# Gate chain of the gated linear attention moved to the projections' slots, and part of the grouped queries' preparation moved behind them

## The diff under test

The gate chain of step n + 1 moves from slots c to c + 6 to slots w to w + 6, eight slots earlier. Its last product, of the keys (`gcu_t` on GpSimd), gets a name of its own, `gcu_p`, and stands in slot w + 8. The transposes `gtr` move from w to w + 6 and the chunk scores `gsc` from w + 6 to w + 7, where they share PSUM bank 5 with the chain. Branch B's two query projections of a step move from w + 2 and w + 4 to w + 9 and w + 12. In the grouped half the two small products `n2a` and `n2b` move from w + 2 and w + 4 to w + 8 and w + 10, and the two halves of the next projection `n1` stand in slots w + 11 and w + 12 in place of the first units from w - 1 on; `n2b_o` stands three slots after its product instead of four. Since a step's chain now runs before the transposes and scores of the step ahead, the two semaphores that count them get new values, from `gpe_at` and `gdv_at`; the other hunks of the diff, left out here, put these in.

```diff
--- before.py
+++ after.py
@@ -451,8 +451,8 @@
     norm_k = 11 <= n < 15
     if norm_k:
         parts(2, "n1", n - 11)
-    elif 15 <= n < 31:
-        parts(2, "n1", n - 11)
+    elif n == 15:
+        parts(2, "n1", 4)
     if i < 4:
         parts(2, "gp", h, i, 2)
         if i < 3:
@@ -501,7 +501,7 @@
             put(s + 2, "n2a_x", *args)
         if kind == "n2b":
             put(s + 2, "n2b_s", *args)
-            put(s + 4, "n2b_o", *args)
+            put(s + 3, "n2b_o", *args)
         if kind == "gg":
             for k in range(6):
                 put(s + 2 + k, f"gg_{k}", *args)
@@ -510,35 +510,40 @@
 
         if n:
             put(w, "got", n - 1)
-        put(w, "gtr", n)
-        put(w + 1, "gtr_e", n)
-        put(w + 6, "gsc", n)
-        put(w + 7, "gsc_e", n)
+        if n < 31:
+            put(w, "gsp", n + 1)
+            put(w + 1, "gsp_x", n + 1)
+            put(w + 2, "gsp_l", n + 1)
+            put(w + 3, "gcu", n + 1)
+            put(w + 4, "gcu_q", n + 1)
+            put(w + 5, "gcu_d", n + 1)
+            put(w + 5, "gcu_k", n + 1)
+            put(w + 6, "gcu_t", n + 1)
+        put(w + 6, "gtr", n)
+        put(w + 7, "gtr_e", n)
+        put(w + 7, "gsc", n)
+        put(w + 8, "gsc_e", n)
+        if n < 31:
+            put(w + 8, "gcu_p", n + 1)
         for q in range(4):
             put(c + 2 * q, "gkv", n, q)
             put(c + 2 * q, "gst", n, q)
             put(c + 2 * q + 1, "gin", n, q)
             if (n % 4, q) != (3, 3):
                 put(c + 2 * q + 1, "gsb", n, q)
-        if n < 31:
-            put(c, "gsp", n + 1)
-            put(c + 1, "gsp_x", n + 1)
-            put(c + 2, "gsp_l", n + 1)
-            put(c + 3, "gcu", n + 1)
-            put(c + 4, "gcu_q", n + 1)
-            put(c + 5, "gcu_d", n + 1)
-            put(c + 5, "gcu_k", n + 1)
-            put(c + 6, "gcu_t", n + 1)
         fin = (n // 8, 8 - n % 8) if n % 8 >= 5 else (n // 8 - 1, 0) if n % 8 == 0 and n else None
         if fin:
             put(w + 1, "gfs", *fin)
         units = projections(n)
         if n < 15:
-            project(w + 2, ("q", 2 * n + 2, 0, True), 5)
-            project(w + 4, ("q", 2 * n + 3, 0, True), 5)
+            project(w + 9, ("q", 2 * n + 2, 0, True), 5)
+            project(w + 12, ("q", 2 * n + 3, 0, True), 5)
         elif n < 31:
-            project(w + 2, ("n2a", n - 11, 0, True), 5)
-            project(w + 4, ("n2b", n - 11, 0, True), 5)
+            project(w + 8, ("n2a", n - 11, 0, True), 5)
+            project(w + 10, ("n2b", n - 11, 0, True), 5)
+        if 15 <= n < 30:
+            project(w + 11, ("n1", n - 10, 0, False), 5)
+            project(w + 12, ("n1", n - 10, 1, True), 5)
         bank = 6
         for u, it in enumerate(units):
             s = w - 1 + (u * 9 // len(units) if len(units) > 9 else u)
@@ -580,7 +585,7 @@
     for tb in range(NB):
         ahead += [("k", 0, tb, 0, True), ("v", 0, tb, 0, True)]
     ahead += [("q", 0, 0, True), ("q", 1, 0, True)]
-    first = {5: ("gsp", 0), 6: ("gsp_x", 0), 7: ("gsp_l", 0), 8: ("gcu", 0), 9: ("gcu_q", 0), 10: ("gcu_d", 0), 11: ("gcu_k", 0), 12: ("gcu_t", 0)}
+    first = {5: ("gsp", 0), 6: ("gsp_x", 0), 7: ("gsp_l", 0), 8: ("gcu", 0), 9: ("gcu_q", 0), 10: ("gcu_d", 0), 11: ("gcu_k", 0), 12: ("gcu_t", 0), 13: ("gcu_p", 0)}
     for n, it in enumerate(ahead):
         yield (it[0],) + it[1:-2] + (-1, True, banks[n % 6])
         if n:
@@ -611,6 +616,20 @@
         return blk // 8, blk % 8 // 2, blk % 2
     n = (blk - 32) // 2
     return n, n % 4, blk % 2
+
+
+def gpe_at(n, x):
+
+    if x in (SP, CU):
+        return 4 * n - 2 + x if n else x
+    return 4 * n + 2 + x if n < 31 else 4 * n + x
+
+
+def gdv_at(n, x):
+
+    if x <= MK:
+        return 8 * n - 3 + x if n else x
+    return 8 * n + 5 + x if n < 31 else 8 * n + x
 
 
 def step_of(n):
@@ -871,15 +890,15 @@
             for q in range(4):
                 ins = e.transpose(ps[5].bitcast(BF16)[:, TT(q)], t.kt[:, TT(q)], ident)
             ins.then_inc(s.gpe.h, 1)
-            free[5] = (s.gdv.h, s.gdv.at(8 * n + KC, l))
+            free[5] = (s.gdv.h, s.gdv.at(gdv_at(n, KC), l))
         elif kind == "gsc":
             n = a[0]
             take(5)
-            e.wait_ge(s.gdv.h, s.gdv.at(8 * n + QT, l))
+            e.wait_ge(s.gdv.h, s.gdv.at(gdv_at(n, QT), l))
             for q in range(4):
                 ins = e.matmul(ps[5][:, TT(q)], t.kt[:, TT(q)], t.qt[n % 2][:, TT(q)], start=True, stop=True)
             ins.then_inc(s.gpe.h, 1)
-            free[5] = (s.gdv.h, s.gdv.at(8 * n + M2, l))
+            free[5] = (s.gdv.h, s.gdv.at(gdv_at(n, M2), l))
         elif kind == "gkv":
             n, q = a
             h, d, gi = step_of(n)
@@ -1364,13 +1383,13 @@
             e.wait_ge(s.adv.h, s.adv.at(3 * r + 2, l))
             alone()
             done(e.tensor_tensor(out=t.t1[:], in0=t.t1[:], in1=t.t2[r > 0][:], op=ALU.add), s.asum, r)
-        elif kind == "gcu_t":
+        elif kind == "gcu_p":
             n = a[0]
             h, d, gi = step_of(n)
             e.wait_ge(s.gqk.h, s.gqk.at(h * 8 + gi * 2 + 1, l))
-            e.wait_ge(s.gdv.h, s.gdv.at(8 * n + MK, l))
+            e.wait_ge(s.gdv.h, s.gdv.at(gdv_at(n, MK), l))
             if n:
-                e.wait_ge(s.gpe.h, s.gpe.at(4 * (n - 1) + SC, l))
+                e.wait_ge(s.gpe.h, s.gpe.at(gpe_at(n - 1, SC), l))
             alone()
             done(e.tensor_tensor(out=t.kt[:], in0=t.kTc[:, TB(gi)], in1=t.eg[:], op=ALU.mult), s.gpo, n)
         elif kind == "gfs":
@@ -1403,9 +1422,9 @@
 
     s, t, dr = K.s, K.t, K.dr
     n, w = sl // 16, sl % 16
-    if w == 1 and n in (7, 15, 23):
+    if w == 1 and n in (6, 14, 22):
         h = n // 8
-        e.wait_ge(s.gpe.h, s.gpe.at(4 * n + SP, l))
+        e.wait_ge(s.gpe.h, s.gpe.at(gpe_at(n + 1, SP), l))
         e.dma_start(out=t.wup[:].rearrange("p b c -> p (b c)"), in_=dr[f"wCup{l}"][:, (h + 1) * 256:(h + 2) * 256]).then_inc(s.wup.h, 16)
     if w == 4 and n in (4, 12, 20):
         h = n // 8

...
```

More of the change, by code:

```diff
@@ L889, in mixers_pe @@
             if q == 0:
-                e.wait_ge(s.gdv.h, s.gdv.at(8 * n + KC, l))
+                e.wait_ge(s.gdv.h, s.gdv.at(gdv_at(n, KC), l))
                 if d == 0:
@@ L900, in mixers_pe @@
                 take(6)
-                e.wait_ge(s.gdv.h, s.gdv.at(8 * n + M2, l))
+                e.wait_ge(s.gdv.h, s.gdv.at(gdv_at(n, M2), l))
             ins = e.matmul(ps[6][:, TT(jt)], t.vtok[:, gi * 4 + jt, :], t.ms[d][:, jt, :], start=True, stop=(w is None))
@@ L1007, in mixers_act @@
             n = a[0]
-            e.wait_ge(s.gpe.h, s.gpe.at(4 * n + SP, l))
+            e.wait_ge(s.gpe.h, s.gpe.at(gpe_at(n, SP), l))
             e.activation(out=t.sp[:], in_=ps[5][:], func=AF.Exp, scale=-1.0).then_inc(s.gac.h, 1)
@@ L1015, in mixers_act @@
             n = a[0]
-            e.wait_ge(s.gpe.h, s.gpe.at(4 * n + CU, l))
+            e.wait_ge(s.gpe.h, s.gpe.at(gpe_at(n, CU), l))
             if n:
-                e.wait_ge(s.gdv.h, s.gdv.at(8 * (n - 1) + QT, l))
+                e.wait_ge(s.gdv.h, s.gdv.at(gdv_at(n - 1, QT), l))
             e.activation(out=t.eb[:], in_=ps[5][:], func=AF.Exp, scale=-1.0 / 16, bias=t.lnsc[:, 0:1]).then_inc(s.gac.h, 1)
@@ L1205, in mixers_dve @@
                 elif h:
-                    e.wait_ge(s.gdv.h, s.gdv.at(8 * (8 * h - 1 - gi) + QT, l))
+                    e.wait_ge(s.gdv.h, s.gdv.at(gdv_at(8 * h - 1 - gi, QT), l))
                 e.tensor_copy(out=(t.qTc, t.kTc)[which][:, TB(gi)], in_=ps[b][:]).then_inc(s.gqk.h, 1)
@@ L1217, in mixers_dve @@
             e.tensor_copy(out=t.ends[:, d, 4 * gi + 1:4 * gi + 5], in_=tiles[:, :, end]).then_inc(s.gdv.h, 1)
-            e.wait_ge(s.gdv.h, s.gdv.at(8 * n + DC, l))
+            e.wait_ge(s.gdv.h, s.gdv.at(gdv_at(n, DC), l))
             e.scalar_tensor_tensor(out=t.dec[:, d, 4 * gi:4 * gi + 4], in0=t.ends[:, d, 4 * gi + other:4 * gi + other + 4], scalar=128.0, in1=tiles[:, :, mid],
                                    op0=ALU.mult, op1=ALU.mult).then_inc(s.gdv.h, 1)
-            e.wait_ge(s.gdv.h, s.gdv.at(8 * n + DD, l))
+            e.wait_ge(s.gdv.h, s.gdv.at(gdv_at(n, DD), l))
             e.memset(tiles[:, :, mid:mid + 1], float(128.0 ** -0.5)).then_inc(s.gdv.h, 1)
-            e.wait_ge(s.gdv.h, s.gdv.at(8 * n + MQ, l))
+            e.wait_ge(s.gdv.h, s.gdv.at(gdv_at(n, MQ), l))
             e.wait_ge(s.gqk.h, s.gqk.at(h * 8 + gi * 2, l))
@@ L1234, in mixers_dve @@
             n = a[0]
-            e.wait_ge(s.gpe.h, s.gpe.at(4 * n + TR, l))
+            e.wait_ge(s.gpe.h, s.gpe.at(gpe_at(n, TR), l))
             e.tensor_copy(out=t.ktok[:].rearrange("p a b -> p (a b)"), in_=ps[5].bitcast(BF16)[:, 0:512]).then_inc(s.gdv.h, 1)
@@ L1241, in mixers_dve @@
             early, late = slice(0, 64), slice(64, 128)
-            e.wait_ge(s.gpe.h, s.gpe.at(4 * n + SC, l))
+            e.wait_ge(s.gpe.h, s.gpe.at(gpe_at(n, SC), l))
```

(2 more changed lines are left out.)

## The computation

```python
def token_mixer(h, ...):
    proj = h @ w_in
    # (A) grouped-query attention, 8 heads on 2 key/value heads of width 64
    qa = axial_rope(rmsnorm(heads(a_q, A_HEADS), g_a_q), *ang_a)
    ka = axial_rope(rmsnorm(heads(a_k, A_KV_HEADS), g_a_k), *ang_a)
    ya = blocked_attention(qa, ka, va, A_HEAD_DIM ** -0.5)
    # (B) multi-head latent attention, 8 heads
    yb = blocked_attention(qb[:, :, None], kb, vb, (B_NOPE_DIM + B_ROPE_DIM) ** -0.5)[:, :, 0]
    # (C) bidirectional gated linear attention, 4 heads of 128
    la_f = heads(jax.nn.log_sigmoid(c_af @ w_c_af_up + b_c_af) / C_TAU, C_HEADS)
    la_b = heads(jax.nn.log_sigmoid(c_ab @ w_c_ab_up + b_c_ab) / C_TAU, C_HEADS)
    oc = bidir_gla(qc, kc, vc, la_f, la_b)
    yc = merge_heads(rmsnorm(oc, g_c_out)) * jax.nn.silu(c_g)

def gla_chunked(q, k, v, log_a):
    b = jnp.cumsum(log_a.reshape(shp + (dk,)), axis=3)
    q_t = q * jnp.exp(b)
    k_t = k * jnp.exp(-b)
    scores = jnp.where(causal, q_t @ k_t.T, 0.0)
    intra = scores @ v
    # a state is carried from chunk to chunk: state = decay * state + k^T v
    return intra + q_t @ state_before_the_chunk
```

## The kernel as it stood

| | before |
|---|---|
| median of the runs | 4342.73 us (4334.61 to 4884.5, three runs) |
| profiled execution | 4343.31 us |
| span of its slowest core | 4341.7 us (cores 4311.0 to 4341.7) |
| TensorE matmul busy | 3902.7 us, 90% |
| ScalarE busy | 1870.2 us, 43% |
| VectorE busy | 1531.5 us, 35% |
| GpSimd busy | 825.1 us, 19% |
| softmax exponentials (line 991) | 1024 of 1044 ns, 1026.2 us |

### One profiled run, no edit

How to read it: one execution, slowest core, us unless ns; L and a number is a source line. 1 busy time by engine, 2 the same in 40 slices (tenths; PEclk the granted TensorE clock), 3 DMA queues, 4 the chain that set the end, 5 groups by cost and what they waited for, 6 DMA issues and landing times.

```text
span 4341.7 us, 86713 instructions; the slowest of 8 cores (4311.0 to 4341.7 us)
## 1 busy us (share of the span) xinstructions
PE 3902.7 (90%) x31237; PEld 2325.9 (54%) x31237; DVE 1531.5 (35%) x3222; ACT 1870.2 (43%) x2751; POOL 825.1 (19%) x959
## 2 busy tenths in 40 slices
PE   5888888899999998988988899959989899998994
PEld 2555554444444443655545444546758667576571
DVE  4555555522422224555554422521112112111134
ACT  3688898922422113788898722311101111111112
POOL 0121222233100000021221233321211111111201
PEclk8999999999999999999999999979999999999997
DMA  5001211042573340001211132638879788787897
GB/s 134 2 14 26 45 41 39 24 75 40 160 147 96 79 92 34 9 10 29 47 45 35 38 56 34 146 70 147 158 134 163 144 148 151 142 147 138 165 191 215
DMA packets 116521, 391.73 MB, mean 90 GB/s; under 512 B 19184, under 2 KB 30960, under 8 KB 97904
## 3 DMA queue, kind: packets, MB, share of 16 engines
q0 software_dynamic: 65008, 275.09, 35.9%
q1 hardware_dynamic: 51072, 110.65, 8.0%
HBM read 576.98 MB, written 49.61 MB: 144 GB/s over the span
## 4 chain that ended last, share of the span: by engine, by line
PE 74%; ACT 8%; issue 7%; DMA 6%; DVE 4%; POOL 1%; DVEq 0%; SPq 0%; ACTq 0%; POOLq 0%
PE ps L2201 17%; PE ps L2223 9%; PE ps L1555 8%; PE ps L1746 7%; PE ps L763 5%; PE ps L787 4%; ACT PT L991 4%; PE ps L1569 4%; PE ps L1768 3%; PE ps L839 2%; PE ps L764 2%; PE ps L1639 2%; PE ps L805 2%; DMA yt<-yst,mtab_t 2%; PE ps L843 1%
## 5 line engine op out<-in xcount | busy, mean ns | idle before, releaser
L991 ACT ACTIVATE PT<-ps 128x1024 bf16<-128x1024 f32 x1024 | 1026.2, 1044 | 195.9 <-PE ps L764 192.0
L2201 PE MATMUL ps<-xgT,wgu_t 128*128 128x256 bf16 (+1 forms) x7168 | 852.9, 283 | 76.5 <-issue 32.4
L2201 PEld LDWEIGHTS ps<-xgT,wgu_t 128*128 128x128 bf16 x7168 | 710.6, 99 | 220.2 <-issue 82.7
L2272 ACT ACTIVATE sge<-ps 128x304 f32<-128x304 f32 x448 | 166.7, 421 | 742.9 <-PE ps L2201 731.8
L2223 PE MATMUL ps<-wdn_t,aT 128*128 128x512 bf16 x2072 | 455.5, 379 | 3.7 <-DVE yst L2313 3.7
L2337 DVE TENSOR_TENSOR aT<-ps,sge 128x304 bf16<-128x304 f32 x448 | 191.8, 469 | 636.6 <-PE ps L2201 636.6
L1555 PE MATMUL ps<-hT,wm_t 128*128 128x512 bf16 x1536 | 362.9, 379 | 0.0
L2223 PEld LDWEIGHTS ps<-wdn_t,aT 128*128 128x128 bf16 x2072 | 200.8, 98 | 240.0 <-issue 7.5
L1746 PE MATMUL ps<-hT,wf_t 128*128 128x512 bf16 x1408 | 304.7, 379 | 0.0
L1581 ACT ACTIVATE sg<-ps,vec 128x512 bf16<-128x512 f32 x192 | 131.7, 687 | 353.4 <-PE ps L1555 352.7
L1555 PEld LDWEIGHTS ps<-hT,wm_t 128*128 128x128 bf16 x1536 | 150.3, 98 | 181.3 <-issue 0.2
(11 more groups left out here) (301 smaller groups left out, 5988.9 us busy)
## 6 DMA issues: line engine op xcount, KB each, us to landing
wgu_t<-wE POOLq DMA_DIRECT2D x112, 1024.0 KB, 9.8
wdn_t<-wEd POOLq DMA_DIRECT2D x112, 512.0 KB, 7.0
wf_t<-wF POOLq DMA_DIRECT2D x22, 1024.0 KB, 8.2
ropeAt<-ropeA SPq DMA_DIRECT2D x40, 512.0 KB, 4.2
wm_t<-wM POOLq DMA_DIRECT2D x48, 384.0 KB, 4.6
xrb<-x SPq DMA_DIRECT2D x19, 512.0 KB, 5.9
xra<-x SPq DMA_DIRECT2D x16, 512.0 KB, 9.6
x<-xrb SPq DMA_DIRECT2D x16, 512.0 KB, 6.9
```

Source lines behind the costliest of these rows:

```text
L991: e.activation(out=t.PT[sl % 3][:], in_=src, func=AF.Exp, scale=scale).then_inc(s.ex.h, 1)
L2201: ins = e.matmul(ps[banks[2 * v + i]][:, 0:b - a], wv[:, v, c, k, :], t.xgT[:, k, a:b], start=(k == 0), stop=(k == 7))
L2272: e.activation(out=t.sge[n % 3][:, 0:HALF], in_=ps[GU_BANKS[ch % 2][i]][:, 0:HALF], func=AF.Silu).then_inc(s.es.h, 1)
```

## Timing with the edit

The edit cost 3.0% of the run time.

The changed kernel takes 4475.74 us (median; 4464.21 to 4668.04) against 4344.84 us of the kernel before in the same session: ratio 1.0302, 95% interval 1.0284 to 1.0320. It is slower by 131 us, where 4300 us was forecast. In some executions of every kernel here the cores of one die ran at a lower granted clock and took longer (4668.04 us is one); the ratios leave these out, among them half of the fourteen executions of the last experiment.

A forecast was written before the change was run, and what follows sets the result against it. ScalarE and TensorE were taken to limit each sixteen-slot step in turn. From 4343 us, 64 us came off for balancing and 21 us went back for the grouped half: 4300 us, between 4252 and 4342 us.

The forecast's parts named there:

- Step 1: Attention slots: ScalarE limits the gate chain's stretch, TensorE the projections'; about 2.3 us a step could return, 70 us a layer.
- Step 2: Gate activations moved beside the projections: under half the spare time returns, 32 us a layer, 64 us in all.
- Step 3: Grouped half: later rotary products, table load and swapped-query copies cost 0.7 us a step, 30 steps, 21 us.
- The rotary table's load: Grouped half: single table loads only after the rotary product, 5.0 us to land, next use three slots behind; within 21 us.
- The late copies: Grouped half: swapped queries made about two slots before their scores, copies need 2.0 us plus issue; within the 21 us.
- The other side that was named: Grouped steps: table's load delays the copies, TensorE waits 2.5 us each, 75 us; balancing returns only 50 us; 4368 us.

The follow-up runs named there:

- the last experiment: VectorE's evictions of transposed keys and chunk scores one slot earlier, added to the changed kernel with the scaling in slot w+12; ratio 1.0062 to the kernel before.

## Looking back

### Why the prediction was wrong

The change made the kernel slower by 131 us, from 4344.84 to 4475.74 us, ratio 1.0302 (1.0284 to 1.0320). The forecast was 4300 us.

**The cause.** A layer's mixers run as 512 slots of one softmax exponential each; sixteen slots make a step, which begins at slot w. The change moves a grouped query block's rotary products later, and with them the scaling that finishes the block, from slot w+8 to slot w+13. The swapped copy of the block, made by two DMAs, then lands after the scores want it. TensorE waits about 3.1 us at each of 32 block pairs, 100.2 us in both layers, and in the stretch behind one of these waits, of 3.06 us, the granted clock is 0.50, 1.2 GHz, so that the products of 512 columns take 0.60 us instead of 0.39 us. The loss lies where the moved items of the grouped queries lie: slots 256 to 511 of both layers took 843.8 instead of 714.1 us, slots 0 to 255 took 741.0 instead of 742.9 us. With only the scaling put one slot earlier in the changed kernel it took 4368.14 us: the waits for the copies fell to 20.9 us, and 107.6 of the 131 us came back. With the scaling alone put off to slot w+13 in the kernel before, it took 4499.03 us, 155 us more; in slot w+12 it took 4346.72 us, no more than before (ratio 1.0005).

**Step 1, what bounds the stretches: right.** In the stretch of the gate chain TensorE waited for ScalarE's exponentials, and beside the projections ScalarE had room. The change moved that as said: the waits for the exponentials fell from 123.6 to 56.1 us over both layers. The size read from it was too large: 2.3 us of spare time a step makes some 70 us a layer, but the whole wait for the exponentials that could come back was 60.0 us in layer 0.

**Step 2, 64 us returned by the balance: wrong.** The waits for the exponentials fell by nearly that, 67.5 us over both layers, but the time did not follow. Slots 0 to 255 of a layer show the moved gate chain almost without the moved grouped items. There the exponentials' wait fell by 22.5 us over both layers (48.8 to 26.3 us), and the two stretches took 370.4 and 370.6 us instead of 371.0 and 371.9 us: 1.9 us came back. Other waits took the place: 12.2 us for VectorE's eviction of the transposed keys; 8.1 us for the weights `wAq`, whose load was issued in layer 0 1.7 us later than before (471.0 against 469.3 us) while the first product that reads them came due 9 us sooner (473.3 against 482.5 us); and 6.7 us for the first of the late copies. In slots 256 to 511 the balance is seen best with the scaling one slot earlier and the copies mostly in time. There the exponentials' wait is 36.8 us less than before the change (75.2 to 38.4 us) and the time 23.9 us more (714.1 to 738.0 us), with new waits of 20.9 us for what is left of the copies' lateness, 11.6 us for the eviction of the chunk scores, 10.3 us for the gain product and 5.2 us for the transposed keys.

The last three are evictions of PSUM bank 5. The prediction counted ScalarE's spare time and never followed that bank. Chain, transposes, scores and the two small products used it before too; the change puts transposes, scores and small products close behind each other and adds the next grouped projection. With the evictions of keys and scores one slot earlier, slots 0 to 255 of layer 1 took 367.3 us instead of 370.5 us, 371.9 us before the change: these evictions hold a few us a layer back there. Over the whole kernel the ratio of 1.0062 (1.0031 to 1.0093) does not show it.

**Step 3, 21 us for the grouped half: the term that was mis-sized.** It had two parts. The rotary table's load cost nothing: VectorE waited for it once, 0.4 us, between 500 and 900 us, since it is issued as soon as the rotation product has read the old table and has 5.1 us (614.42 to 619.56 us) before the next use, against 4.2 us to landing. The late copies cost 100.2 us of waiting. The copies themselves took the 2.0 us that the prediction used. From the start of the scaling to the scores 3.59 us passed (618.77 to 622.36 us), which the two slots that the prediction allowed, at 1.39 us a slot before the change (355.5 us for 256 slots), miss by 0.8 us, about its price. What it left out is the distance from data to scaling: the sum was ready at 615.82 us, and the scaling started at 618.77 us, because VectorE takes its list in order and two items ahead of it waited, the running state's product 1.95 us for TensorE and the gain product 1.07 us for ScalarE. The Trainium skill, "DMA: Bandwidth & Descriptors", section "Anatomy of one DMA — SWDGE (gpsimd) path", gives about 2.0 us as a transfer's fixed part on GpSimd's path; the copies here take another path, issued by SyncE, and show 2.0 us from issue to landing with their 64 KB of data.

**What had no term: the clock.** On the same core TensorE was busy 58.8 us longer with the same instructions, mean granted clock 0.954 instead of 0.967, and idle 62.1 us longer; the two make up the 120.9 us by which that core's span grew. Of the longer busy time 55.4 us lie in slots 256 to 511, where the mean granted clock was 0.91 instead of 0.98 to 0.99, and 2.4 us in slots 0 to 255, where it was 0.98 to 0.99 in both kernels. Nearly half of the loss is thus slower work in the half that has the waits, not the waits themselves.

**The other side that was named.** The prediction's way to a slower kernel was TensorE waiting 2.5 us at each grouped step, 75 us in all, for 4368 us. The wait was there, at 3.1 us, though no delay by the table's load was needed for it. That estimate was still 108 us too low: it gave back 50 us that did not come and had no term for the clock.

**What moved it and what did not.** With the halves of the next projection back in their old slots the kernel took 4465.65 us and waited 79.6 instead of 100.2 us for the copies. In the wait looked at, 2.62 us, the block's scaling started 1.0 us after its data instead of 3.0 us, but the scores came due 2.0 us after the data instead of 3.5 us, as the slots before them were shorter. So taking the gain product from ahead of the scaling gained little, and the projection's new place is not what costs the 131 us.

**What stays open.** With the scaling one slot earlier, 24 us over before are left (ratio 1.0050, 1.0034 to 1.0066). On the core looked at slots 256 to 511 hold them, 23.9 us: 13.8 us of added idle time and 10.1 us of longer busy time. How much of it each of the remaining waits costs was not isolated. TensorE's busy time over the whole span, 3926.3 against 3902.7 us, says less: 17.2 us of that difference lie ahead of slot 0 and in slots 0 to 255 of layer 0, at granted clocks of 0.78 and 0.96 against 0.87 and 0.99 before, and only two of the eight cores show the lower clock ahead of slot 0. A kernel with the moved gate chain and no moved grouped item was not run; slots 0 to 255 are what stands for it.

### What to carry to other kernels

When an item is moved in an engine's in-order list, count its slack from the last consumer backwards: landing of the copy, issue, the item itself, and everything that stands ahead of it in that engine's list, each with what it waits for. A slot is no fixed time: put off alone in the kernel before, the scaling cost nothing in slot w+12 and 155 us in slot w+13. Hold a sum over spare busy time against the waits that it would remove, 70 us a layer against 60.0 us here, and follow each shared PSUM bank through its new order of users before counting half of it: here 67.5 us less waiting for one engine brought new waits for others, and no time back. And where the rows show the clock falling behind a wait of some microseconds, add that to its price: here 100.2 us of waits came with 58.8 us of slower products.

### What the runs showed of the hardware that was not expected

The price of a wait was larger than the wait. Behind a wait of 3.06 us the granted clock was 0.50 for the 4.04 us that were looked at, 0.74 over the next 3.60 us, and then 1.00 again, and over the whole span the slower products cost 58.8 us beside 62.1 us of added idle time. In the kernel before with only the scaling put off the same two terms on the same core were 42.6 us (3902.7 to 3945.3 us busy) and 91.6 us of added idle time, in a span longer by 134.2 us.
